# Second mixer's heads: the squares summed by two rounded products, and the next head's first levels ahead of the normed output

### What is the reference?

```python
def rms_norm(x, w):
    xf = x.astype(jnp.float32)
    return xf * lax.rsqrt(jnp.mean(xf * xf, axis=-1, keepdims=True) + RMS_EPS) * w.astype(jnp.float32)

def hgrn2_mixer(u, w_in, lb, norm_w, w_out):
    ...
    q, fz, v, g = jnp.split(u @ w_in, 4, axis=-1)
    log_f = jnp.logaddexp(jnp.log(lb), jnp.log1p(-lb) + jax.nn.log_sigmoid(fz))
    k = (1.0 - lb) * jax.nn.sigmoid(-fz)
    ...
    b_cs = jnp.cumsum(chunked(log_f, k_dim), axis=2)
    def step(s_prev, inp):
        q_, kk, v_, b_ = inp
        dec = jnp.exp(jnp.where(mask, b_[:, :, None] - b_[:, None, :], -jnp.inf))
        scores = jnp.einsum('blhk,bshk,blshk->bhls', q_, kk, dec)
        o = jnp.einsum('bhls,bshv->blhv', scores, v_) + jnp.einsum('blhk,bhkv->blhv', q_ * jnp.exp(b_), s_prev)
        ...
    o = rms_norm(o, norm_w).reshape(bsz, seq, D_MODEL) * jax.nn.silu(g.astype(jnp.float32))
    return o.astype(u.dtype) @ w_out
```

### What does the change do?

It writes the squares a second time in the rounded form (`hs_hi`, ACT), takes the rest `hs_lo` on DVE, and sums both over the partitions by two products in that form, with the ones rounded too, in place of one float32 product. On ACT the next head's `begin` (exponents of level 0, copy of q, k, exponent of level 1) stands ahead of `unit(3h + 7)` and of the norm; the norm's last step (`normed`) stands behind levels 2 and 3 of the next head. DVE writes levels 2 and 3 of the next head ahead of the norm. POOL waits for q alone before its first product. TensorE takes 18 slices ahead of the first head and not 16, and 5 and 1 around the sum of squares and not 3 and 3.

```diff
@@ hgrn_pool
                     if i == 0:
-                        pool.wait_ge(k_ready, h + 1)
+                        pool.wait_ge(free_act, FA_HGRN + 2 * h + 1)
                     d = hdd[:, i % 4]
                     nc.gpsimd.tensor_tensor(halves_of(d, m, True), ...).then_inc(w_ready, 1)
+                    if i == 0:
+                        pool.wait_ge(k_ready, h + 1)
                     nc.gpsimd.tensor_tensor(halves_of(d, m, False), ...).then_inc(w_ready, 1)
@@ hgrn_act
             def begin(h):
                 level(h, 0)
-                level(h, 1)
                 act.wait_ge(tile_done, t0 + (8 + 3 * h + 2))
                 nc.scalar.activation(hq[:], bank[0], ACT.Copy).then_inc(free_act, 1)
                 act.wait_ge(free_dve, h + (FD_HGRN + 1))
                 nc.scalar.activation(hk[:], hlk[:], ACT.Exp, scale=-1.0).then_inc(k_ready, 1)
-
+                level(h, 1)
+
+            def normed(h):
+                act.wait_ge(on_ready, h * 2 + 2)
+                own.did(nc.scalar.activation(carried[:, 7:8], ho[:, 0:1], ACT.Copy))
+                nc.scalar.activation(a_hi[:, h, 0:T], ho[:], ACT.Copy).then_inc(bhi_ready, 1)
+                b_at.add()
+
+            nc.scalar.activation(ones_r[:], ones, ACT.Copy).then_inc(osq_ready, 1)
...
                 level(h, 2)
                 level(h, 3)
-                if h == 0:
+                if h:
+                    normed(h - 1)
+                else:
                     unit(4)
...
                 level(h, 4)
+                level(h, 5)
                 unit(3 * h + 5)
                 act.wait_ge(vt_done, h + 1)
                 nc.scalar.activation(hvt[:], ...).then_inc(vt_ready, 1)
-                level(h, 5)
                 level(h, 6)
                 unit(3 * h + 6)
...
                 nc.scalar.activation(hkd[:], bank[6], ACT.Square).then_inc(osq_ready, 1)
+                nc.scalar.activation(hs_hi[:], bank[6], ACT.Square).then_inc(osq_ready, 1)
                 if h < 7:
+                    begin(h + 1)
                     unit(3 * h + 7)
                 act.wait_ge(ovar_done, h + 1)
...
-                if h < 7:
-                    begin(h + 1)
-                act.wait_ge(on_ready, h * 2 + 2)
-                own.did(nc.scalar.activation(carried[:, 7:8], ho[:, 0:1], ACT.Copy))
-                nc.scalar.activation(a_hi[:, h, 0:T], ho[:], ACT.Copy).then_inc(bhi_ready, 1)
-                b_at.add()
+            normed(7)
@@ hgrn_dve
             for h in range(8):
-                level(h, 2)
-                level(h, 3)
...
                     level(h + 1, 0)
                     level(h + 1, 1)
+                dve.wait_ge(osq_ready, 2 * h + 3)
+                nc.vector.tensor_tensor(hs_lo[:], hkd[:], hs_hi[:].bitcast(F32), ALU.subtract).then_inc(osq_low, 1)
+                if h < 7:
+                    level(h + 1, 2)
+                    level(h + 1, 3)
                 dve.wait_ge(orstd_ready, h + 1)
@@ hgrn_pe
-            fill(16)
+            fill(18)
...
                 pe.wait_ge(kd_ready, h + 1)
+                if h:
+                    pe.wait_ge(on_ready, 2 * h - 1)
...
-                fill(3)
-                pe.wait_ge(osq_ready, h + 1)
-                nc.tensor.matmul(bank[4], ones, hkd[:], start=True, stop=True).then_inc(ovar_done, 1)
-                fill(3)
+                fill(5)
+                pe.wait_ge(osq_ready, 2 * h + 3)
+                nc.tensor.matmul(bank[4], ones_r[:], hs_hi[:], start=True, stop=False)
+                pe.wait_ge(osq_low, h + 1)
+                nc.tensor.matmul(bank[4], ones_r[:], hs_lo[:], start=False, stop=True).then_inc(ovar_done, 1)
+                fill(1)
```

More of the change, by code:

```diff
@@ L49 @@
 FD_HGRN = BASE + GROUPS * 14 + BLOCKS * 8 + 8
+FA_HGRN = FA_PLE[0] + 8 + 8
 FD_PROJ = FD_HGRN + 8 + 8 + BLOCKS * 8 + 8 + 24
@@ L331, in two_blocks @@
         level_masks = sb("level_masks", [P, len(LEVELS) * P], F32, hg)
+        hs_hi = sb("hs_hi", [P, T], F32R, hg)
+        hs_lo = sb("hs_lo", [P, T], F32R, hg)
+        ones_r = sb("ones_r", [P, P], F32R, hg)
         masks = [level_masks[:, i * P:(i + 1) * P] for i in range(len(LEVELS))] + [ident]
@@ L420, in two_blocks @@
         NS = NL + 1
-        sc_clear = sem("sc_clear")
+        osq_low = sem("osq_low")
         def sq_slot(k):
@@ L584, in hgrn_dve @@
             dve.wait_ge(alo_ready, ALO[3] + KD)
-            nc.vector.memset(hsc[:], 0.0).then_inc(sc_clear, 1)
+            own.did(nc.vector.memset(hsc[:], 0.0))
             def forget(n):
@@ L629, in hgrn_dve @@
             level(0, 1)
-            dve.wait_ge(sc_clear, 1)
+            own.wait()
+            level(0, 2)
+            level(0, 3)
             for h in range(8):
-                level(h, 2)
-                level(h, 3)
                 for i in range(NS):
@@ L671, in hgrn_pe @@
             fa0, blo0, wlo0 = fa(), b_at(), chunk(3)
+            assert fa0 == FA_HGRN, (fa0, FA_HGRN)
             def tile_slice(n, k, b, hi, lo):
```

### What does the profiler show before the change?

One profiled execution on the slowest core, in us unless ns is written; L12 is line 12 of the kernel. 1 busy time (PEld: TensorE's weight loads), 2 busy tenths in 40 slices (PEclk: granted clock), 3 DMA queues, 4 the chain that ended last, 5 costly groups with the idle time before them and its releaser, 6 DMA issues.

```text
span 2282.2 us, 31346 instructions
## 1 busy us (share of the span) xinstructions
PE 2233.9 (98%) x12303; PEld 1824.5 (80%) x12303; DVE 928.5 (41%) x1521; ACT 878.1 (38%) x1253; POOL 1220.8 (53%) x1058
## 2 busy tenths in 40 slices
PE   8999999999999999999999999999999999999998
PEld 6777777788888777777778888877888889889897
DVE  5556554611111632666551111157554236414233
ACT  4343343624224454555362423435333224222223
POOL 3665666645454465888765444445313245555555
PEclk9999999999999999999999999999999999999999
DMA  5222212232222222211232233222311113333232
GB/s 158 74 63 86 74 62 85 77 102 92 92 92 93 92 89 68 66 56 56 66 103 92 92 97 104 90 95 71 100 48 38 56 56 93 93 93 93 92 97 79
DMA packets 236567, 189.68 MB, mean 83 GB/s; under 512 B 9295, under 2 KB 225804, under 8 KB 236316
## 3 DMA queue, kind: packets, MB, share of 16 engines
q1 hardware_dynamic: 234190, 183.78, 26.2%
q10 hardware_dynamic: 2254, 4.18, 0.6%
HBM read 185.83 MB, written 2.10 MB: 82 GB/s over the span
## 4 chain that ended last, share of the span: by engine, by line
PE 88%; POOL 4%; DVE 3%; ACT 3%; issue 2%; DMA 0%; SPq 0%; DVEq 0%; ACTq 0%; POOLq 0%
PE ps L2908 44%; PE ps L3181 12%; PE ps L1470 8%; PE ps L679 4%; PE ps L3047 3%; PE ps L2950 3%; PE ps L2960 2%; POOL hdd L460 2%; POOL hdd L458 2%; PE ps L1821 1%; PE ps L1571 1%; POOL w_lo L1976 1%; PE ps L747 1%; PE ps L3314 1%; DVE xc L2593 1%
## 5 line engine op out<-in xcount | busy, mean ns | idle before, releaser
L1976 POOL TENSOR_TENSOR w_lo<-raw,w_hi 128x512 fp32r<-128x512 f32 (+2 forms) x756 | 909.5, 1236 | 907.6 <-ACT w_hi L2154 891.2
L2154 ACT ACTIVATE w_hi<-raw 128x2048 fp32r<-128x2048 f32 (+2 forms) x187 | 324.7, 1737 | 525.4 <-PE ps L2908 348.6
L2908 PE MATMUL ps<-b_hi,w_hi 128*128 128x512 f32 (+1 forms) x1080 | 360.9, 360 | 2.0 <-POOL w_lo L1976 2.0
L2908 PE MATMUL ps<-b_hi,w_lo 128*128 128x512 f32 (+1 forms) x1080 | 361.8, 360 | 0.0
L2908 PE MATMUL ps<-b_lo,w_hi 128*128 128x512 f32 (+1 forms) x1080 | 360.3, 359 | 0.0
L2908 PEld LDWEIGHTS ps<-b_hi,w_hi 128*128 128x128 f32 x1080 | 193.0, 188 | 36.8 <-POOL w_lo L1976 2.5
L2908 PEld LDWEIGHTS ps<-b_hi,w_lo 128*128 128x128 f32 x1080 | 191.7, 188 | 32.3 <-issue 0.5
L2908 PEld LDWEIGHTS ps<-b_lo,w_hi 128*128 128x128 f32 x1080 | 192.0, 188 | 31.6
L2908 PE MATMUL ps<-a_hi,w_lo 128*128 128x512 f32 x512 | 202.5, 396 | 0.0
L2908 PE MATMUL ps<-a_lo,w_hi 128*128 128x512 f32 x512 | 201.3, 393 | 0.0
L2908 PE MATMUL ps<-a_hi,w_hi 128*128 128x512 f32 x512 | 201.1, 393 | 0.0
(11 more groups left out here) (436 smaller groups left out, 4295.6 us busy)
## 6 DMA issues: line engine op xcount, KB each, us to landing
raw<-in_mlp_w_dram SPq DMA_DIRECT2D x128, 512.0 KB, 4.3
raw<-in_w_up_dram SPq DMA_DIRECT2D x44, 512.0 KB, 5.0
raw<-in_ssd_w_in_dram SPq DMA_DIRECT2D x40, 512.0 KB, 4.8
raw<-in_hgrn_w_in_dram SPq DMA_DIRECT2D x48, 256.0 KB, 3.2
raw<-in_w_in_dram SPq DMA_DIRECT2D x24, 512.0 KB, 5.2
raw<-in_w_down_dram SPq DMA_DIRECT2D x20, 512.0 KB, 3.9
raw<-in_ssd_w_out_dram SPq DMA_DIRECT2D x16, 512.0 KB, 4.2
raw<-in_ple_w_gate_dram SPq DMA_DIRECT2D x12, 512.0 KB, 4.0
```

Of the source, the lines that this page charges most:

```text
L1976: last = nc.gpsimd.tensor_tensor(w_lo[:, slot, piece], raw[:, slot, i * q:(i + 1) * q], w_hi[:, slot, piece].bitcast(F32), ALU.subtract)
L2154: nc.scalar.activation(w_hi[:, slot, at:at + n], raw[:, slot, 0:n], ACT.Copy).then_inc(whi_ready, 1)
L2908: last = nc.tensor.matmul(ps[:, b + s, 0:nn], w[:, k, m * P:(m + 1) * P], v[:, k, c0 + s * nn:c0 + (s + 1) * nn], start=(k == 0 and first) ...
```

### How long did it take before?

| What | Measured |
|---|---|
| time, median of 3 | 2285.61 us |
| profiled execution, its own time | 2283.97 us |
| its span | 2282.2 us |
| TensorE busy (PE) | 2233.9 us, 98% of the span |
| GpSimd busy (POOL) | 1220.8 us, 53% |
| VectorE busy (DVE) | 928.5 us, 41% |
| ScalarE busy (ACT) | 878.1 us, 38% |
| granted TensorE clock, mean of the span | 0.998 |
| first and last product of squares and ones (L793) | start at 928.0 and 1122.4 us |

### Did it help?

Slower: a run takes 0.72% more time than it did.

The changed kernel takes 2302.07 us (median of 4 runs, 2300.43 to 2302.93) against 2285.77 us of the kernel before beside it: 16.3 us more, a ratio of 1.0072 with a 95% interval of 1.006 to 1.0084. It is slower, as forecast, but by three times the 4.9 us that were forecast, and above the range. The profiled execution took 2302.06 us.

A forecast was written before the change was run, and what follows sets the result against it. The prediction took TensorE and POOL to bind together inside a head. Some 0.7 us of delay per head over seven heads made 5 us, with TensorE's saving lost in the wait: 2290.5 us, range 2281 to 2297.

The forecast's parts named there:

- the delay per head: At each of seven heads POOL's late start, less two estimated deductions, was to cost some 0.7 us, 5 us in all.
- POOL's start: POOL's cut of unit 3h + 7, before the next head, was to end at 989.6, 1.6 us later than before.
- ACT's part: ACT's high part of unit 3h + 7, behind a second square and all of begin, was to last to 986.8.
- The 0.4 us off for POOL's first products: Estimate: about 0.4 us less, as POOL's first products no longer run beside DVE's levels 2 and 3.
- The 0.5 us off for slack: Estimate: 0.5 us of the delay in a head taken off for slack before the last score.
- the rounded sum: Two rounded products for 0.46 us replace a 0.86 us float32 sum: TensorE saves 0.4 us per head, lost in waiting.
- The way to the other side: POOL makes up its late start, TensorE sets the pace, gaining 0.8 us per head: 2279 us; faster by over 0.2%: 0.17.

### Why the prediction had the direction right and the size wrong

The prediction said that the kernel gets slower, since ACT's high part of the weight unit 3h + 7 now stands behind the next head's begin, POOL cuts that unit before it starts the head, and TensorE, which already ran close to POOL, loses its saving in the wait. That mechanism is the main cause of the 16.3 us: POOL began a head 2.20 us later, and TensorE, which had waited 1.0 us at the first scores of all heads together, waited 2.05 us at that of each of seven heads. It is shown by two runs. With only that one line put back ahead of begin, everything else as changed, the kernel took 2285.61 us, level with the kernel before (ratio 1.0001, 0.9992 to 1.001). And the kernel before with only that line moved behind begin took 2317.07 us.

**The step that failed** is the delay per head: 1.6 us for POOL's later start, less 0.4 us for faster first products and 0.5 us for slack before the last score, which left 0.7 us a head. POOL's start was put too low and the slack was not there; and what TensorE's clock does behind a wait was not in the sum. Measured from one copy of o to the next, a head became 1.66 us longer where the clock stayed up (27.72 to 29.38 us) and 2.57 us where it did not (30.3 us). Term by term:

- *POOL's start, forecast 1.6 us later.* It came 2.20 us later (8.68 us behind the copy of o in place of 6.48). ACT's part was well sized: forecast, its high part ends 5.3 us behind the copy of o, measured 5.37. Most of what was missed is 0.45 us in POOL's cut, 3.27 us in place of 2.82: its last op now begins inside DVE's gate product and takes 1.18 us, the others 0.74.
- *The 0.4 us off for POOL's first products.* Right in size: the two of level 0 take 1.44 us in place of 1.8, and the first score starts 1.73 us later (10.14 us behind the copy of o in place of 8.41).
- *The 0.5 us off for slack.* There was none. From the first score to the next copy of o it is 19.31 us in the kernel before and 19.25 us in the changed one at full clock: nothing of the delay comes back. Most of that stretch is TensorE's own list of products, 18.68 us where it waits for nothing; the rest, some 0.6 us, is waiting for POOL at later scores in both kernels.
- *The clock, not in the sum at all.* Behind the 2 us of idle time at the first score the granted clock fell to 0.50, the 1.2 GHz level, for about 3 us in four of the seven distances between copies of o; each is 0.9 us longer than the three at full clock. With three slices per head moved into the idle time, POOL as late as ever, the clock stayed at 1.00 in all but the last head, those heads were 28.7 us, and the kernel took 2298.12 us. The Trainium skill, TensorE: Matmul & The Clock Gate, What's actually happening, has it that the slow clock is the default and that activity lifts it; the traces agree with its two levels and with the fall behind idle time. The traces do not say why three of the seven waits, just as long, were not followed by a fall.
- *The end of the mixer, not in the sum.* The changed kernel takes two slices more ahead of the first head, has two fewer at the end, and waits there 2.2 us for the last low part of the normed output. From the last copy of o to the next norm that is 0.7 us more (43.8 against 43.1 us).

Seven times 1.66, four times 0.9 and 0.7 make 15.9 us. All these come from the two profiled executions, whose spans differ by 18.1 us; the medians differ by 16.3. The other 2.3 us of the spans lie behind the mixer, in code that both kernels share: the granted clock is 0.93 and 0.90 there from 1780 to 1800 us in the changed kernel's execution, and 1.00 in the other. Such falls come and go between the profiled kernels, so a difference of 2 us between two profiled spans says little by itself.

The prediction held the rounded sum to save 0.4 us of TensorE per head, lost in waits. With the float32 sum put back alone the kernel took 2303.26 us, so it was indeed worth next to nothing there. It paid little elsewhere: with the unit ahead of begin the float32 sum was 3 us faster than the rounded one (2282.46 against 2285.61 us), 2 us of it in the heads, where POOL starts 5.43 us behind the copy of o and not 6.18; that the second square on ACT and the subtraction on DVE delay it is argued from their places. The rounded sum leads only in the kernel with the unit ahead of ACT's wait for o, by 0.14 us a head over the shortest heads measured with the float32 sum (26.95 against 27.09 us), which had the unit ahead of begin.

The way to the other side that the prediction named, 2279 us with TensorE setting the pace, is what the change gives with the unit's high part ahead of ACT's wait for o, and three slices at the end ahead of the last wait: 2278.93 us, faster than both kernels (ratio 0.997, 0.9959 to 0.9982). That the number agrees is partly luck, since the three slices were no part of it; without them it is 2282.64 us.

What stays open: what those three slices are worth by themselves. The wait they fill falls from 2.2 to 0.2 us, and the end of the mixer gets 2.0 us shorter in three pairs of traces, but in the totals that shows in one pair of kernels (3.7 us) and not in two others.

### What carries over to other kernels?

When a stretch of one engine's list moves ahead, ask which other engine's next work now stands behind it: here a 1.05 us op on ACT, an engine 38% busy, let POOL stand idle 6 to 7 us a head and cost 16 us. Read idle time from the products' own row and not from the weight loads', and give a delay no slack unless the engine behind it really idles later on. An early place is safe only if the op's inputs are there, or if what it holds up has room: ahead of o the same op held the copy of o behind a transfer that had not landed in both kernels. It gained in the one where five slices lay ahead of TensorE's sum of squares and k did not hang on the norm (2282.64 against 2302.07 us), and lost in the one with three slices, where k did (2290.89 against 2284.22 us).

### What did the runs show of the hardware that was not expected?

Behind an idle time of 2.05 us TensorE's granted clock fell to half in four heads of the changed kernel and stayed at 1.00 in three others. The same idle time made a head 2.57 us longer than before where the clock fell and 1.66 us where it did not. The clock also fell where the products' row shows no idle time: to 0.50 over 1790 to 1792 us of the changed kernel's execution, in the second block, with the row busy throughout from 1780 us on (the ends of products are modelled, so short gaps can be hidden). Why is not shown.

POOL's ops stretch beside DVE's, but only beside some. The last of the four ops of POOL's cut in one head of the changed kernel (durations in ns: least, median, most; first and last start), and the two ops of DVE's norm in that head:

```profile
L1999 POOL TENSOR_TENSOR w_lo<-raw,w_hi x1: 1176/1176/1176, 993.1 to 993.1; 128x256 fp32r<-128x256 f32 x1
```

```profile
992.16 0.75 DVE L677 SCALAR_TENSOR_TENSOR ho<-ho,pcol,ps 128x512 f32<-128x512 f32 x1 [2.82 <-ACT ps L582]
992.94 0.73 DVE L680 TENSOR_TENSOR ho<-ho,xc 128x512 f32<-128x512 f32 x1
```

The op that began at 993.1, inside DVE's product of two SBUF tiles, took 1.18 us and ended 0.6 us behind it; the three before it, two of them beside DVE's op that reads one operand from PSUM, took 0.74 us each. The Trainium skill, SBUF — State Buffer, SBUF: two separate sides, says that a DVE op with two SBUF inputs and a GpSimd op that reads SBUF shut each other out of a shared port pair; the trace agrees for this pair of ops.
